# Weaving a block's projections head by head into its differential attention

### What does this kernel compute?

```python
q, k, v, z = project(h);  qc, kc, vc, zc = project(hc)   # each 1024 wide
q, k = apply_rope(q, cos, sin), apply_rope(k, cos, sin)
k_all, v_all = concat([k, kc]), concat([v, vc])
def diff(qq, kk, vv, gate):
    o1 = sweep_attention(qq[..., 0, :], kk[..., 0, :], vv)
    o2 = sweep_attention(qq[..., 1, :], kk[..., 1, :], vv)
    o = rms_norm(o1 - lam * o2, subln_g) * (1.0 - lam_init)
    return (o.reshape(...) * silu(gate)) @ w_out
y, yc = diff(q, k_all, v_all, z), diff(qc, kc, vc, zc)
```

### Which lines change?

The query, key, value and gate tiles of later heads are placed in `fill_da`, one call a round; the first head's tiles come ahead of the attention. The gate tiles (`z_2`) leave their banks by a plain copy into `K2`; SiLU, product and split are a new step `zgate`, all eight of them after the last gate tile, and the first tile of `w_out0` waits for them one by one. The scores no longer use two of the projections' three banks: the ring of four becomes two.

```diff
-        da_banks = [sc_bank[0], sc_bank[1], lin[1], lin[2]]
-                    ring = da_banks if len(cb["units"]) == 2 else sc_bank
-                    u["ring"], u["bank"] = len(ring), ring[u["u"] % len(ring)]
+                    u["bank"] = sc_bank[u["u"] % 2]
...
+        wide_2("q_2", 0, Q2)
+        wide_2("k_2", 0, K2)
+        rope_2(Q2, 0)
+        values_2(0)
+        rope_2(K2, 0)
+        wide_2("q_2", 1, Q2)
+        roped_2 = [n_rope[0]]
...
+        def gate_early(t):
+            z_early.append(t)
+            lin_step("z_2", t, DT, True, W2, 2 * T, ("act", K2))
         def fill_da():
             h, part = divmod(fills[0], 3)
...
+            nxt = h + 1
+            if part == 0 and nxt < DA_HEADS:
+                rope_2(Q2, nxt)
+                wide_2("k_2", nxt, K2)
+            elif part == 1 and nxt < DA_HEADS:
+                rope_2(K2, nxt)
+                roped_2.append(n_rope[0])
+                if h < 3:
+                    values_2(2 * h + 2)
+                else:
+                    gate_early(len(z_early))
+            elif part == 2 and nxt + 1 < DA_HEADS:
+                wide_2("q_2", nxt + 1, Q2)
+            elif len(z_early) < 7:
+                gate_early(len(z_early))
...
         for t in range(8):
-            lin_step("z_2", t, DT, True, W2, 2 * T, ("zgate", Q2, ZH, ZL))
-            if t == 0:
-                sub_apply(DA_HEADS - 1)
+            n_z[0] += 1
+            rot_uses.append(("z", n_z[0]))
+            steps.append(("zgate", {"t": t, "z": n_z[0], "slot": len(rot_uses) - 1, "g": lin_of["z_2", t]}))
...
+                        if s["stage"] == "w_out0" and s["t"] == 0:
+                            pe.wait_ge(gate_used, kk + 1)
...
-                    pe.wait_ge(exped, i - 1 if i < unit_da + 4 else i + 1 - u["ring"])
+                    pe.wait_ge(exped, i - 1)
...
+            def zgate(s):    # ScalarE
+                after_lin(act, s["g"])
+                rot_free(act, s["slot"])
+                scal.activation(rot[:, s["slot"] % 2, :], K2[:, s["t"], :], ACT.Silu).then_inc(silu_2, 1)
...
+            def zgate(s):    # VectorE
+                dve.wait_ge(silu_2, s["z"])
+                t, r = s["t"], rot[:, s["slot"] % 2, :]
+                chain(vec.tensor_mul(r, r, Q2[:, t, :]))
+                two_parts(ZH[:, t, :], ZL[:, t, :], r).then_inc(gate_used, 1)
```

More of the change, by code:

```diff
@@ L193, in program @@
         gate_used = sem("gate_used")
+        silu_2 = sem("silu_2")
         dve_chain, act_chain = sem("dve_chain"), sem("act_chain")
@@ L628, in program, with rope_2, wide_2, values_2 @@
         W2 = operand(WH, WL, True, ops2)
[L629 to L636, removed]
+        def rope_2(dst, t):
+            rope_step(dst[:, t, 0:T], 32, tab2[:, 0, :], tab2[:, 1, :], lin_of["q_2" if dst is Q2 else "k_2", t])
+        def wide_2(stage, t, dst):
+            lin_step(stage, t, DT, True, W2, 2 * T, ("act", dst))
+        def values_2(t):
             for part in range(2):
                 lin_step("v_2", t, DT, False, W2, 2 * T, ("tok", V2, t, None), "split", part)
-            if t == 0:
-                rope_step(K2[:, 7, 0:T], 32, tab2[:, 0, :], tab2[:, 1, :], n_lin[0] - 3)
-        roped_2 = n_rope[0]
+        wide_2("q_2", 0, Q2)
[5 more added lines that the diff above has]
+        roped_2 = [n_rope[0]]
         assert ada_at[0] == DT * ADA_GROUPS
@@ L659, in head_da @@
                               for i in range(2)]
-                    us.append({"segs": segs, "scale": DA_HD ** -0.5, "rt": None, "mm": mm, "need_g": stage_last["v_2"],
-                               "need_rope": roped_2})
+                    us.append({"segs": segs, "scale": DA_HD ** -0.5, "rt": None, "mm": mm, "head": h})
                 if part < 2:
@@ L673, in head_da @@
                 made.append({"units": us, "blocks": blocks, "out": (0, 128), "pv": pv, "copies": copies, "head": h,
-                             "first": True, "last": True, "evac": ("copy", Q2[:, h, :], 512)})
+                             "first": True, "last": True, "evac": ("copy", Q2[:, h, :], 512), "need_v": h // 2 * 2})
             return made
@@ L690, in sub_apply @@
                                     "heads": heads_before + h + 1}))
+        z_early = []
+        def gate_early(t):
+            z_early.append(t)
+            lin_step("z_2", t, DT, True, W2, 2 * T, ("act", K2))
         def fill_da():
@@ L706, in program @@
         sub_apply(DA_HEADS - 2)
+        for t in range(len(z_early), 8):
+            lin_step("z_2", t, DT, True, W2, 2 * T, ("act", K2))
+            if t == len(z_early):
+                sub_apply(DA_HEADS - 1)
         for t in range(8):
-            lin_step("z_2", t, DT, True, W2, 2 * T, ("zgate", Q2, ZH, ZL))
-            if t == 0:
-                sub_apply(DA_HEADS - 1)
+            n_z[0] += 1
+            rot_uses.append(("z", n_z[0]))
+            steps.append(("zgate", {"t": t, "z": n_z[0], "slot": len(rot_uses) - 1, "g": lin_of["z_2", t]}))
         NY = new_norm(D, 2 * T)
@@ L939, in products @@
                     pe.wait_ge(heads_out, s["groups"])
-                if s["stage"] == "z_2":
-                    pe.wait_ge(exped, unit_da + 6 * DA_HEADS)
                 if s["stage"] == "w_out":
@@ L945, in products @@
                     after_lin(pe, stage_last["up"])
-                if s["stage"] in ("w_out0", "w_out1"):
+                if s["stage"] == "w_out1":
                     pe.wait_ge(gate_used, s["z"])
@@ L1055, in score @@
                     pe.wait_ge(ada_ready, ADA_GROUPS)
-                if "need_rope" in u:
+                if "head" in u:
+                    pe.wait_ge(roped, roped_2[u["head"]])
+                elif "need_rope" in u:
                     pe.wait_ge(roped, u["need_rope"])
-                after_lin(pe, lin_of["q_x", u["need_q"]] if "need_q" in u else u["need_g"])
+                if "need_q" in u:
+                    after_lin(pe, lin_of["q_x", u["need_q"]])
+                elif "need_g" in u:
+                    after_lin(pe, u["need_g"])
                 for c0, w, q_, k_, st, sp_ in u["mm"]:
@@ L1074, in values @@
                 pe.wait_ge(pt_ready, cb["c"] + 1)
+                if "need_v" in cb:
+                    after_lin(pe, lin_of["v_2", cb["need_v"]])
                 if cb["first"] and cb["g0"]:
@@ L1321, in _ @@
                   "transp": transp, "rope": rope, "gates": gates_, "hvalues": hvalues,
-                  "silu_c": silu_c_, "adaout": adaout}
+                  "silu_c": silu_c_, "adaout": adaout, "zgate": zgate}
             pos = stream = 0
@@ L1703, in _ @@
                   "values_out": values, "rope": rope, "hprep": hprep, "hform": hform, "htake": htake, "evac": evacuate,
-                  "adaturn": adaput}
+                  "adaturn": adaput, "zgate": zgate}
             pos = stream = 0
```

### What did one profiled run look like?

One profiled execution on the slowest core, in us unless ns is written; L12 is line 12 of the kernel. 1 busy time (PEld: TensorE's weight loads), 2 busy tenths in 40 slices (PEclk: granted clock), 3 DMA queues, 4 the chain that ended last, 5 costly groups with the idle time before them and its releaser, 6 DMA issues.

```text
span 1495.9 us, 22118 instructions
## 1 busy us (share of the span) xinstructions
PE 1272.3 (85%) x8336; PEld 1113.0 (74%) x8336; DVE 811.3 (54%) x1600; ACT 588.0 (39%) x1045; POOL 53.5 (4%) x57
## 2 busy tenths in 40 slices
PE   3899998987976798999998989997777898796886
PEld 3899887887965798988897968894334676685486
DVE  3565544558736755555665444426775432654653
ACT  3684345342211243433333336634433222443442
POOL 0000000002112000000000000000000000010000
PEclk9899999998977799999999979997896899588998
DMA  6254443432321253378865722230000122022020
GB/s 235 88 185 152 141 142 113 140 115 85 99 71 57 85 174 112 115 267 298 294 232 198 262 78 93 96 107 21 1 1 1 57 85 85 28 71 71 1 85 29
DMA packets 46810, 170.80 MB, mean 114 GB/s; under 512 B 5201, under 2 KB 5841, under 8 KB 46065
## 3 DMA queue, kind: packets, MB, share of 16 engines
q1 hardware_dynamic: 46080, 165.58, 32.5%
q0 software_dynamic: 624, 3.80, 0.7%
HBM read 168.31 MB, written 1.05 MB: 113 GB/s over the span
## 4 chain that ended last, share of the span: by engine, by line
PE 66%; issue 13%; DVE 11%; ACT 4%; POOL 0%; ACTq 0%; DVEq 0%; POOLq 0%
PE lin L976 15%; PE lin L977 14%; PE lin L978 14%; PE sum_bank L1032 4%; PE lin L990 3%; PE o_bank L1080 3%; PE lin L992 3%; PE lin L991 3%; PE sum_bank L1045 2%; PE score L1103 1%; DVE stat L1587 1%; DVE w_lo L1360 1%; ACT w_hi L1184 1%; PE score L1008 1%; PE score L1060 1%
## 5 line engine op out<-in xcount | busy, mean ns | idle before, releaser
L1360 DVE TENSOR_TENSOR w_lo<-w_raw,w_hi 128x1024 fp32r<-128x1024 f32 (+1 forms) x264 | 319.4, 1213 | 322.4 <-ACT w_hi L1184 301.2
L1184 ACT CAST w_hi<-w_raw 128x1024 fp32r<-128x1024 f32 (+1 forms) x264 | 270.5, 1037 | 160.9 <-PE lin L978 128.1
L976 PE MATMUL lin<-XH,w_hi 128*128 128x256 f32 x448 | 132.8, 297 | 1.1 <-DVE w_lo L1360 0.8
L1032 PEld LDWEIGHTS sum_bank<-ones,sqr 128*128 128x128 f32 x528 | 83.4, 234 | 65.9 <-ACT sqr L1213 58.3
L977 PE MATMUL lin<-XL,w_hi 128*128 128x256 f32 x448 | 129.9, 290 | 0.0
L978 PE MATMUL lin<-XH,w_lo 128*128 128x256 f32 x448 | 129.7, 289 | 0.0
L1032 PE MATMUL sum_bank<-ones,sqr 128*128 128x2 f32 x528 | 82.9, 275 | 55.0 <-ACT sqr L1213 48.5
L976 PE MATMUL lin<-NH,w_hi 128*128 128x256 f32 x416 | 120.4, 289 | 0.0
L977 PE MATMUL lin<-NL,w_hi 128*128 128x256 f32 x416 | 117.7, 283 | 0.0
L978 PE MATMUL lin<-NH,w_lo 128*128 128x256 f32 x416 | 117.7, 283 | 0.0
L976 PEld LDWEIGHTS lin<-XH,w_hi 128*128 128x128 f32 x448 | 89.4, 200 | 5.1 <-issue 5.0
(11 more groups left out here) (325 smaller groups left out, 3109.8 us busy)
## 6 DMA issues: line engine op xcount, KB each, us to landing
w_raw<-in_ada SPq DMA_DIRECT2D x48, 512.0 KB, 5.6
w_raw<-in_w_out SPq DMA_DIRECT2D x24, 512.0 KB, 3.2
w_raw<-in_gate SPq DMA_DIRECT2D x22, 512.0 KB, 6.3
w_raw<-in_up SPq DMA_DIRECT2D x22, 512.0 KB, 3.9
w_raw<-in_ffn_out SPq DMA_DIRECT2D x16, 512.0 KB, 3.9
w_raw<-in_q SPq DMA_DIRECT2D x16, 512.0 KB, 3.4
w_raw<-in_z SPq DMA_DIRECT2D x16, 512.0 KB, 3.2
w_raw<-in_k SPq DMA_DIRECT2D x10, 512.0 KB, 3.3
```

The costliest lines, as they stand in the source:

```text
L976: nc.tensor.matmul(bank[:, 0:W], wh, moving(H, kk), start=first, stop=False)
L1032: last = nc.tensor.matmul(sum_bank[:, 2 * tt:2 * tt + 2], sqr[:, s["m"] % 2, tt * P:(tt + 1) * P], ones[:, 0:2], start=(s["k"] == 0 and tt ...
L1184: scal.copy(w_hi[:, i % HL, 0:n], raw[:, tile["i"] % RAW, 0:n]).then_inc(w_hi_ready, 1)
L1360: vec.tensor_sub(w_lo[:, i % HL, 0:n], raw[:, tile["i"] % RAW, 0:n], w_hi[:, i % HL, 0:n].bitcast(F32)).then_inc(w_lo_ready, 1)
```

### How long did it take before?

| | |
|---|---|
| time, median of 2 | 1497.23 us (1496.81 to 1497.64) |
| profiled execution, its time / its span | 1497.77 / 1495.9 us |
| TensorE busy (matmul) | 1272.3 us, 85% |
| VectorE busy | 811.3 us, 54% |
| ScalarE busy | 588.0 us, 39% |
| granted TensorE clock, mean | 0.911 |
| HBM read | 168.31 MB |

### Faster or slower?

New time over old: 1.0084, so slower.

| | before | after |
|---|---|---|
| time, median | 1500.93 us (10 runs) | 1513.26 us (11 runs) |
| ratio after / before | | 1.0084, 95% interval 1.0071 to 1.0096 |
| profiled execution's span | 1495.9 us | 1511.8 us |
| TensorE busy | 1272.3 us | 1287.1 us |
| granted TensorE clock, mean | 0.911 | 0.903 |

The kernel became 0.8% slower, about 12 us. Every ratio in this document compares fast runs; one run, of the kernel with two score banks alone (1700.86 us at a clock of 0.712), was slow and enters none. Nearly the whole difference of the spans, 15.9 us, arises between the first query tile and the output projection. Two marks cut that stretch: the end of the last head's product with the values (from the chain of waits), and the start of the squares' sum that stands between the second and the third output tile.

The account below looks back on a forecast made before the run. The prediction took the woven loop as bound by TensorE: -60 us from weaving, +9 us lost in rounds and +11 us for gating gave -40 us, so 1457 us, with 1438 to 1476 us likely.

Parts of the forecast that it names:

- The step that failed: Woven loop: VectorE, with under 155 us of work in over 210, should follow, losing 0.4 us per round, 9 us.
- a loss of 9 us: Woven loop: allowance of 0.4 us lost in each of the attention's 24 rounds, added to the sum.
- The rival that came true: Woven loop: in-order engines make round and tile wait for each other; gating's 11 us on top, 1508 us; no separate chance.
- the attention's matmuls: Differential attention: matmuls worth about 86 us at full clock, so at most 60 of 146 us can go.
- the loop at TensorE's pace: Woven loop: if bound by TensorE, at most 60 us of the attention's 146 us can go.
- The gating: After the last gate tile: eight steps, some 16 us with activation, partly hidden by TensorE's first output tile; charged 11 us.

### Why was the prediction wrong?

**The main cause.** The kernel came out 0.8% slower because the woven loop gained nothing on balance to set against the price of the moved gating: VectorE's queue held the attention's softmax behind a weight split that had to wait for the end of the running tile. On VectorE the low part of the weight tile three ahead comes right after the step of the current tile; its rounded part is made by ScalarE, which does so only after copying out the current tile. In the changed kernel VectorE stood there 94.9 us in the loop of 290.9 us, and TensorE was idle for 41.6 us of it. With ScalarE's rounding moved one tile earlier and nothing else changed, the loop took 240.1 us and the kernel 1456.95 us; with VectorE's low part taken one tile later instead, 236.6 and 1459.89 us. Against 1513.26 us that is 56 and 53 us from this one order. The Trainium skill, on the page "TensorE: Matmul & The Clock Gate" (section "Architectural detail: the array is 16× 32×32, not 1× 128×128"), says that the queues of ScalarE and VectorE are strict first in, first out; the trace agrees: in one round ScalarE had done its part of the softmax by 1056.6 us, and VectorE, idle for 5.45 us before the split, took up the work behind it only at 1066.0; the longest such wait is 8.4 us.

**The step that failed** is the one from VectorE's load to its pace: it would have about 100 us of its own work, 26 weight splits and 14 rotations, under 155 us in a loop of over 210, so it should follow, with 0.4 us lost per round, 9 us in all. The sum was right: VectorE was busy 145.88 us in the loop. The conclusion was not: an engine half idle followed badly, because what counted was what its next instruction waited for, not how much it had to do. Where the prediction allowed a loss of 9 us, the changed kernel lost 54.5 us against the one with the earlier rounding, over the same matmuls: 31.4 us of TensorE standing idle, and 23.1 us of longer busy time, because the granted clock in the loop was 0.89 in place of 0.98.

**The rival that came true** was the one named as strongest: engines working in order make a round wait for its tile and the tile for its round, so that the loop costs the sum of both and the gating comes on top, 1508 us. It was close to the right mechanism, but the prediction had not followed the engines' orders to the weight split between two steps, which is what ties the round to the tile. The loop even cost 6.0 to 8.6 us more than the sum, and the time was 1513 us.

**What held.** At full clock the attention's matmuls were put at 106 x 0.81 = 86 us, and the loop at TensorE's pace. Once the wait was gone the stretch from the first query matmul to the last value product took 264.6 us, where attention and tiles one after the other come to 310.4 us: 46 us gained, 51 forecast (60 less the 9 allowed). So weaving was worth about what was forecast, once the engines' order let it pay. That the forecast time, 1457 us, is to a microsecond what the kernel takes with that one rounding moved is in part luck: the gain and the gating's price were both put somewhat too high, the forecast started from 1497 us where the kernel before took 1499.88 us in that comparison, and the four runs lie between 1452.8 and 1463.4 us.

**The gating** was charged 11 us. Moved to the end alone, in the kernel before, it cost 9.4 us; in the changed kernel the stretch behind the attention is 7.2 to 9.8 us longer than the moved tiles account for, by the two prices of a tile. The term was somewhat too large.

**The banks** were not in the sum. Two score banks in place of four, in the kernel before, cost about 6 us, the ratio being 1.0045; there the granted clock in the attention was 0.69 in place of 0.80. In the woven loop the scores waited for an exponential 3.6 us, once; what the two banks cost there was not measured by itself.

### What carries over to other kernels?

Before work is woven between the steps of another stage, follow each engine's queue through one round and ask of every instruction that is not part of the round (a prefetch, a weight split, an evacuation) what it waits for; one that needs the end of the long step takes everything behind it along. Busy shares cannot show this: here no engine was over 86% busy in the loop and the gain was still nothing. The Trainium skill, on the page "Perfetto Trace Analysis" (section "Optimization Strategy"), says that interleaving stages with different limits may help, and that one then looks for what blocks the engine that should be full. Here both were needed: the interleaving alone took 1513 us, more than the 1501 us before it, and 1457 us once the block was moved. When a wait is found, take it away in two different ways; if both give the same time, that is strong evidence that it was the cause.

### What did the runs show that was not expected?

The clock took a large share of the loss. The same 1294 matmuls kept TensorE busy 277.4 us in the changed kernel and 254.3 us with the earlier rounding, the loop's granted clock being 0.89 and 0.98: a gap such as the 4.11 us ahead of the scores was followed by matmuls 0.43 us apart, at 1.2 GHz, where they are 0.227 us apart at 2.4 GHz. So the idle gaps of this loop went with a cost beyond their length; that they brought the clock down is read from the order in the trace and was not tested by itself.

Waits that remain can be free. With the earlier rounding VectorE still waited 42.4 us in front of the low parts, with the later low part 2.7 us, and yet the two kernels differ by only 3 us, and the other way (1456.95 and 1459.89 us, each with runs spread over some 10 us).
